# Index key and its swap in one weight slot, two narrow products in column groups, index columns only for tokens that are read

### Which function is being tuned?

```python
gk = log_sigmoid((h @ gk1) @ gk2 + gk_b) / 16          # gk1: 1024 x 16
q, k, v, qi, ki, wi = split(h @ w_in, ...)             # qi: 8 heads x 64, ki: 64, wi: 8 columns
qi = rope(qi);  ki = rope(rms_norm(ki, idx_k_norm));  wi = wi * 8 ** -0.5
raw = einsum('qhd,kd->qhk', qi_block, ki) * 64 ** -0.5
score = einsum('qhk,qh->qk', relu(raw), wi_block)
score = where(causal & (k_pos < 16), 1e30, score)      # meta keys are always taken
score = where(causal, score, -inf)
top_val, top_idx = top_k(score, 128)                   # the q block then attends to these keys only
```

### Which lines change?

First block: `gk1` leaves the weight stream (26 groups become 25). It is loaded beside the low-rank weights, 128 x 256 more in the same transfer, and multiplied in plain fp32 as eight products with 32 stationary columns, right after group 0's first eight. The four partial sums in the four strips are added by the next product, whose weights `gk2` are repeated in each strip.

DSA: 31 groups become 29. Own and swapped key share group 0 (64 columns each). `wi` is loaded during DA (128 x 256) by ScalarE's queue, scaled by the norm's gain on VectorE, and multiplied as eight column-grouped fp32 products with the unnormalised `h`, after group 2. The two key halves are multiplied by cosine and sine, and a new product with a 0/1 matrix `fold` adds them and doubles the result; a product with `fold8` turns and adds the index weights. Group 0 computes 512 columns in one part, groups 1 to 4 (the index queries) 400 columns in one part: the first 128 query tokens and the meta keys are never read. The numbers in `ROUNDS_AT` and `IDX_AT` are two lower, so their places among the queries, keys and values stay the same.

```diff
-N_IN1 = 26
+N_IN1 = 25
-N_DSA = 31
+N_DSA = 29
@@ PE, DSA
-    G_WI, G_QI, G_Q, G_K, G_V = 2, 3, 7, 15, 23
+    G_QI, G_Q, G_K, G_V = 1, 5, 13, 21
-            if g < G_WI:
-                pe.wait_ge(S["once_dve"], 3)
-            elif g == G_WI:
-                pe.wait_ge(S["once_dve"], 5)
+            if g < G_QI:
+                pe.wait_ge(S["once_dve"], 4)
             elif g < G_Q:
                 pe.wait_ge(S["rope_read"], 8 + (g - G_QI) // 2 + 1)
...
+        def index_weights():
+            pe.wait_ge(S["once_dve"], 2)
+            for k in range(KT):
+                r = slice(32 * (k % 4), 32 * (k % 4) + 32)
+                last = mm(psum[r, 5, 0:NL], wi_w[:, k, :], h[:, k, LATER], start=k < 4, stop=k >= 4)
+            last.then_inc(S["once_pe"], 1)
...
+        def index_key_folded():
+            pe.wait_ge(S["once_dve"], 7)
+            mm(psum[:, 7, 0:T1], fold[:, :], k_own, start=True, stop=True).then_inc(S["once_pe"], 1)
...
+            if g == 2:
+                index_weights()
             if g == 3:
+                index_key_folded()
                 index_weights_turned()
...
+        def dsa_parts(g):
+            return (KEYS_PART,) if g < G_QI else (LATER_PART,) if g < G_Q else ALL
+        KEYS_PART, LATER_PART = (META, T2), (P, T2)
@@ DVE, DSA, after norm_scale(4)
+        V.tensor_scalar(k_own, bank(0), col("idx_norm"), col("half_sign"), ALU.mult, ALU.mult)
+        st.link(V.tensor_tensor(k_rs, rs[:, KEYS], rs[:, KEYS], ALU.mult))
+        scale_tables()
...
+        st.did(V.tensor_tensor(k_rs[0:64], cosT[0:64, KEYS], k_inv[0:64], ALU.mult))
+        st.link(V.tensor_tensor(k_rs[64:P], sinT[64:P, KEYS], k_inv[64:P], ALU.mult))
         ve.wait_ge(S["once_pe"], 3)
+        V.tensor_tensor(wch[:, LATER], psum[:, 5, 0:NL], rs[:, LATER], ALU.mult).then_inc(S["once_dve"], 1)
+        ve.wait_ge(S["once_dve"], 4)
+        V.tensor_tensor(k_own, k_own, k_rs, ALU.mult).then_inc(S["once_dve"], 1)
+        rope(8, S_DSA, G_QI)
+        ve.wait_ge(S["once_pe"], 5)
+        V.tensor_copy(ki2[:, KEYS], bank(7)).then_inc(S["once_dve"], 1)
...
+        rope(9, S_DSA, G_QI + 2)
@@ PE, first block
         w = slot(S_IN1)
         for k in range(KT):
             pe.wait_ge(S["hn_ready"], k + 1)
-            last = mm(bank(0), w[:, k, :], h1[:, k, 1:T1 + 1], start=k == 0, stop=False)
+            mm(bank(0), w[:, k, :], h1[:, k, 1:T1 + 1], start=k == 0, stop=False)
+        pe.wait_ge(S["lora_in"], 16)
+        for k in range(KT):
+            r = slice(32 * (k % 4), 32 * (k % 4) + 32)
+            last = mm(psum[r, 1, :], gk1_w[:, k, :], h1[:, k, 1:T1 + 1], start=k < 4, stop=k >= 4)
         last.then_inc(S["slot_used"], 1)
...
-        for g in range(1, 8):
-            in1(g, g)
+        for g in range(1, 7):
+            in1(g + 1, g)
```

163 lines of the change are left out of this document (89 added, 74 removed).

### Where does the old version spend its time?

One profiled execution on the slowest core, in us unless ns is written; L12 is line 12 of the kernel. 1 busy time (PEld: TensorE's weight loads), 2 busy tenths in 40 slices (PEclk: granted clock), 3 DMA queues, 4 the chain that ended last, 5 costly groups with the idle time before them and its releaser, 6 DMA issues.

```text
span 1816.1 us, 33509 instructions
## 1 busy us (share of the span) xinstructions
PE 1729.2 (95%) x14497; PEld 1558.7 (86%) x14497; DVE 953.5 (53%) x1881; ACT 635.5 (35%) x1098; POOL 334.4 (18%) x454
## 2 busy tenths in 40 slices
PE   6999989979998899999999999999899999999997
PEld 3777779858996589999999999799668999999876
DVE  5237695445335865566552115687884555555003
ACT  3254442343114653222222222322584422222222
POOL 0001012001220012222222222122112222222221
PEclk9999979898998999999999999999999999999999
DMA  8521400126994038898898998789404888888995
GB/s 307 167 81 57 176 2 4 55 58 139 227 205 88 1 77 191 180 183 184 181 181 189 200 197 183 173 192 220 95 2 93 183 183 184 183 182 182 198 205 139
DMA packets 82373, 269.11 MB, mean 148 GB/s; under 512 B 11713, under 2 KB 14785, under 8 KB 82097
## 3 DMA queue, kind: packets, MB, share of 16 engines
q0 software_dynamic: 59616, 217.08, 57.0%
q1 hardware_dynamic: 18736, 44.22, 7.0%
q10 hardware_dynamic: 3872, 5.65, 1.1%
HBM read 254.84 MB, written 2.10 MB: 141 GB/s over the span
## 4 chain that ended last, share of the span: by engine, by line
PE 76%; DVE 6%; DMA 3%; issue 1%; ACT 1%; POOL 0%; ACTq 0%; DVEq 0%
PE banks L595 21%; PE banks L596 20%; PE banks L597 20%; PE banks L2048 3%; DMA w_lo<-in_weights 2%; PE banks L648 1%; PE banks L661 1%; DVE stat L1372 1%; PE banks L681 1%; PE banks L1807 1%; PE banks L1808 1%; PE banks L1809 1%; PE banks L724 1%; PE banks L926 1%; DMA w_hi<-in_weights 1%
## 5 line engine op out<-in xcount | busy, mean ns | idle before, releaser
L595 PE MATMUL banks<-hn_hi,w_hi 128*128 128x264 f32 (+1 forms) x2288 | 655.0, 286 | 16.1 <-DMA w_lo<-in_weights 15.3
L596 PE MATMUL banks<-hn_lo,w_hi 128*128 128x264 f32 (+1 forms) x2288 | 649.0, 284 | 0.0
L597 PE MATMUL banks<-hn_hi,w_lo 128*128 128x264 f32 (+1 forms) x2288 | 648.1, 283 | 0.0
L1023 ACT ACTIVATE w_lo<-w_hi 128x1024 fp32r<-128x1024 f32 x207 | 219.4, 1060 | 793.1 <-DMA w_hi<-in_weights 780.2
L595 PEld LDWEIGHTS banks<-hn_hi,w_hi 128*128 128x128 f32 x2288 | 432.6, 189 | 26.7 <-issue 22.3
L596 PEld LDWEIGHTS banks<-hn_lo,w_hi 128*128 128x128 f32 x2288 | 433.8, 190 | 0.2
L597 PEld LDWEIGHTS banks<-hn_hi,w_lo 128*128 128x128 f32 x2288 | 431.4, 189 | 0.0
L978 POOL DMA_DIRECT2D w_hi<-in_weights x207 | 115.6, 559 | 926.3 <-PE banks L597 850.7
L985 POOL DMA_DIRECT2D w_lo<-in_weights x207 | 182.9, 884 | 156.0 <-ACT w_lo L1023 148.3
L595 PE MATMUL banks<-a_hi,w_hi 128*128 128x264 f32 (+1 forms) x506 | 160.5, 317 | 2.1 <-DVE u_in L1541 0.8
L596 PE MATMUL banks<-a_lo,w_hi 128*128 128x264 f32 (+1 forms) x506 | 160.7, 318 | 0.0
(11 more groups left out here) (419 smaller groups left out, 2708.4 us busy)
## 6 DMA issues: line engine op xcount, KB each, us to landing
w_hi<-in_weights POOLq DMA_DIRECT2D x207, 512.0 KB, 5.1
w_lo<-in_weights POOLq DMA_DIRECT2D x207, 512.0 KB, 7.3
ring<-in_weights SPq DMA_DIRECT2D x50, 512.0 KB, 4.4
arena<-arena SPq DMA_DIRECT2D x80, 66.0 KB, 4.6
arena<-arena ACTq DMA_DIRECT2D x64, 66.0 KB, 5.0
arena<-in_gate_w SPq DMA_DIRECT2D x8, 512.0 KB, 3.5
h<-in_xT SPq DMA_DIRECT2D x2, 1024.0 KB, 6.3
arena<-in_alibi SPq DMA_DIRECT2D x1, 1024.0 KB, 6.9
```

Of the source, the lines that this page charges most:

```text
L595: mm(o, w[0][:, j, :], x[0][:, k, lo:hi], start=first, stop=False)
L596: mm(o, w[0][:, j, :], x[1][:, k, lo:hi], start=False, stop=False)
L597: ins_ = mm(o, w[1][:, j, :], x[0][:, k, lo:hi], start=False, stop=last)
L1023: nc.scalar.activation(split_at(n)[1], split_at(n)[0].bitcast(F32), ACT.Copy, scale=-1.0).then_inc(S["w_negated"], 1)
```

### How long did it take before?

| | |
|---|---|
| median of three runs | 1815.38 us |
| span of the profiled execution | 1816.1 us (its own time is not listed apart) |
| TensorE busy | 1729.2 us, 95% |
| VectorE busy | 953.5 us, 53% |
| ScalarE busy | 635.5 us, 35% |
| GpSimd busy | 334.4 us, 18% |
| loaded from HBM | 254.84 MB, 141 GB/s over the span |
| DSA projections | 1086.9 to 1290.5 us of the span |

### What did the forecast say?

TensorE, busy 95% of the span, was taken as the bound. From the profiled span, 1816.1 - 4.9 (first block) - 13.1 (DSA's front) = 1798.1; as that span lies 0.7 above the median, 1797.4 us, range 1793.0 to 1803.0.

### Faster or slower?

The kernel now needs 0.78% less time.

The changed kernel took 1799.07 us in the median of its four runs (1797.78 to 1806.52), the kernel before 1816.49 beside it (1813.02 to 1818.3). The ratio of the two is 0.9922, 95% interval 0.9897 to 0.9947. A second set of six runs on another occasion gave 1804.0 us (1800.69 to 1806.11) beside 1817.03, ratio 0.9925, interval 0.9905 to 0.9945. So the ratio repeats, 0.75 to 0.78% faster, 13.6 to 14.2 us, and the median does not: the first one came out at a gain of 17.4 us, the second at 13.0. The forecast was 18.0 us. Over all executions of this study the kernel before has a mean of 1817.3 us (64 executions) and the changed one 1802.5 (10), 14.8 less.

A forecast was written before the change was run, and what follows sets the result against it.

The forecast's parts named there:

- The prices of TensorE: Matmul times on TensorE: eight narrow products 1.92 us (512 columns) or 1.5 (400), a 400-column group 4.35.
- DSA's front: Stretch up to DSA's second rotary step: that step starts at 1116.4 instead of 1129.5, a gain of 13.1 us.
- the first block: One weight group of 5.59 us goes, narrow products come and partly fill a wait: a gain of 4.9 us.
- rival of serial products: Narrow products in both places run one after another instead of side by side: 7.8 us more, 1805; chance 3%.
- The weights: Rival: in DSA's front weight loads come 1.3 us late in each of five short slots, 6.5 in all, 1804; 7%.
- The selection: Rival: VectorE's top-key selection sets DSA's end, so only the first block's 4.9 us remain: 1810.5; chance 4%.
- The fold: At DSA's fold product TensorE, ready at 1108.5, waits 1.5 us for VectorE's key chain, which ends at 1110.0.
- the rival of 10%: At DSA's fold, VectorE's chain is 1.5 us faster or its reads no hindrance: 1795.5 us; chance 10%.
- the one priced at nothing: Narrower copies in DSA's first two rotary steps cost nothing; later places stay the same relative to the second step.
- a single short drop: TensorE's clock drops to 1.2 GHz once at DSA's fold, 2.9 us long, costing 1.5 us: 1799; chance 15%.
- The rival on the other side: The low clock after DSA's fold lasts over 36 us of dense groups, slower than before; 1817 with 40 us; 1%.

The follow-up runs named there:

- e4: Changed kernel with the eight narrow products of both places in one strip of output rows instead of four: 1807.96 us, ratio 0.9945 to the kernel before.
- after: The profiled execution of the changed kernel, with nothing else altered: 1798.56 us.
- e2: Kernel before with DSA's part of the change alone, first block as it was: 1804.17 us, ratio 0.9928.
- e9: Kernel before with the first block's part of the change alone, run a second time: 1816.83 us, ratio 1.0001.
- e11: Changed kernel with four of the last index queries' eight copies issued from ScalarE's queue instead of SyncE's: mean 1799.2 us.
- e3: Changed kernel with the index queries projected, rotated and scattered for all 528 tokens again: 1805.52 us, ratio 0.9938 to the kernel before.
- e6: Changed kernel with VectorE's index-key chain reordered, so that the key's last product comes sooner: mean 1798.7 us.
- e7: Changed kernel with VectorE's key chain reordered and four of the last index queries' eight copies on ScalarE's queue: 1796.5 us.
- e12: Repeat of e7, the changed kernel with both edits (reordered key chain, copies on two queues): mean 1797.7 us over the ten executions of both.
- e5: The changed kernel again, unaltered, in a second set of runs: 1804.0 us, ratio 0.9925 to the kernel before.
- e8: Changed kernel with the two narrow products of each strip issued one behind the other: 1804.01 us, ratio 0.9919 to the kernel before.
- e10: Kernel before with the first block's part alone, plus four of the last index queries' eight copies on ScalarE's queue: 1813.49 us, ratio 0.9982.
- e1: Kernel before with the first block's part of the change alone, first run: 1816.66 us, ratio 0.9999.

### Why was the prediction right, and where it was not?

**The prices of TensorE held.** 1.92 us for the narrow products, 1.55 where I took 1.5, 4.3 for a group of 400 columns where I took 4.35, 13.1 us for DSA's front, 5.0 for the first block where I took 4.9. e4 against after gives 3.7 times with four strips. The rival of serial products fell with the same rows, and e4 shows what it would have cost. The estimate worked out from the Trainium skill (TensorE: Matmul & The Clock Gate, Part 3, 2.38 times for three column tiles; 2.2 us) would have been 0.3 us too long.

**The weights were not late where I looked**: no wait for `w_lo` in DSA's front in after, and 12.8 us in the costliest group over the whole program against 15.3 before. They were late elsewhere, in some profiles and not in others, up to 2.8 us at a time (the rows with e2 and e9), and a late load delayed ScalarE's root in e11. **The selection** did not bind DSA (4.6 us at its end as before), and e3 shows that columns there are time.

**The fold** waited 0.9 us and the next group 0.2, where I had 1.5 and 0.1. VectorE's key product ended 14.14 us behind the start of the norm's reciprocal, and by my steps 14.16 (1095.84 to 1110.0); TensorE was ready later than I had it, because the small products and the norm sums each took a little more. Over the profiles with this order of the chain the wait is a spread, 0.7 to 2.6 us, and in e11 it was ScalarE's root that came late. A shorter wait, the rival of 10%, is by e6 worth 0.8 to 1.2 us in DSA's front. (1.5 us less would be 1795.9 by the forecast's own sum, not the 1795.5 given for it.)

**The step that failed** is the one priced at nothing: "400 instead of 528 columns in the first two rotary steps' copies on SyncE's queue, which is idle there", together with "From this step on the places of units, rounds and groups are the same as before relative to it". The copies are smaller, and their queue is idle, but they had no slack, and how long they take is not fixed (4.8 us for the last one before, 6.5 in after). What was a wait of 0.2 us before is 1.1 to 2.4 in every kernel with one queue that has either part of the change, and e7, e11 and e12 have none. In the sum this is 0.9 us of the profile of after. I had asked what the copies cost, not who waits for the last of them and with what margin.

**The clock** was in the forecast with a price that came out right by luck, and with the wrong weight. I gave a single short drop 1.5 us and 15%, at the fold. The price was read from a stretch that cut the drop off. In full, columns as in the earlier trace rows, it lasted 6.8 us and not 2.9:
```profile
1295.10:1301.90 6.80, 3.84 (x10) 1.47 (x10) 5.49 (x21) 3.17 (x12) 0.00 (x0) 0.50 0.30 59
```
The drops that came were of 3.4 us in dense groups, 1.5 us each, or of 6.8 in e11. The rival on the other side, 36 us in dense groups, is nowhere near. In the profiles such drops stand at four places, each present in some executions and not in others: at the head of the first block (2.4 us more in e3, e5 and e6, where block 1 took 76 us; 7.6 in e12), at the output projection of DA (1.5 us in e2, e8 and e10, each time 1.0 to 1.3 us behind a wait of 2.1 to 2.4 us for `w_lo`), behind the first index unit (1.5 us in e1, e6, e8, e9) and in the attention's loop (2.8 us in e1, e5, e6). After and e5 are one kernel, and their profiled executions lie 4.9 us apart: 2.5 of it in block 1, 2.9 in attention, 1.1 in DSA's front (of which 0.7 at the index unit), less 1.2 by an earlier head and small ones.
```profile
1272.00:1292.00 20.00, 13.19 (x87) 7.11 (x85) 17.27 (x62) 12.86 (x36) 1.45 (x2) 0.83 0.27 53
```
```profile
1276.00:1296.00 20.00, 14.67 (x69) 7.90 (x69) 15.11 (x57) 10.63 (x31) 0.25 (x1) 0.66 0.26 53
```
The attention's loop in after and in e5: 6.8 us at the lower level in the one, 13.7 in the other, and 69 matmuls against 87 in the same 20 us. The kernel before shows the same dependence by itself: of the 60 executions that list their clock, the 5 with a mean granted clock of 0.980 or 0.981 took 1809.9 to 1814.5 us, the 3 with 0.970 or 0.971 took 1822.9 to 1824.5.

**What stays open.** Kernels with the narrow products of the first block in four strips ran at a mean granted clock of 0.9718 to 0.9746 (after with e5, e1 with e9, e3, e6, e7 with e12, e8, e10, e11); those without, before, e2 and e4, at 0.9754 to 0.9763. About 10 us more of lower clock in the RWKV stage account for most of that (34.1 us from 221 us on in after and six more of these profiles, 30.7 in e1, but 23.9 in e12 as in before, e2 and e4, and 27.3 in e7 and e11). It is not free: from the log gates to the norm that closes the first block, the eight profiles with 30.7 us or more took 302.8 to 304.5 us, the four with 23.9 took 300.9 to 302.6, and e7 and e11 299.2 and 299.7. The longer drops at the head and in the attention cost more. Each stands in four of the eleven profiles with these products (e11's in the attention split in two) and in none of the three without, which is too few to say that they come with the change. Over the whole first block, from its first norm to its last, the eleven took 377.7 us on average (373.0 to 384.0), and before and e2 381.2 and 379.8, so by these profiles some 3 of the 5 us reach the second block. With the 3.2 us lost at the index unit, that leaves for e1 and e9 what the executions show, nothing that can be measured; but it rests on two profiles without the products. So of the 3.2 us that separate the forecast's 18.0 from the 14.8 of the means, 1 is the wait at the first index unit, and the rest is argued to be the clock. Whether the change brings those drops or chance does wasn't tried.

**The numbers.** 1797.4 us with a range of 1793 to 1803 held the first median, 1799.07, and the mean 1802.5; it did not hold the second median, 1804.0. The ratio of the forecast, 0.990, lies just inside the first measured interval and just outside the second. I also took the profiled span, 1816.1, for the profiled execution's time; of the three on record only 1817.6 fits it (1.8 us lie around the span of after). The forecast stands on the median by its working, so nothing followed from it.

### What carries over to other kernels?

Price a removed matmul by TensorE's own rows, then look at each transfer that somebody waits for and write down its margin, not its cost: a copy that lands 0.1 us ahead of its reader is on the critical path already. When an engine issues copies for another, look at what it does late for that, as ScalarE's negation in e10. Where TensorE stands on a wait of some 2 us in a dense stretch, count the wait and, more often than not, 1.5 to 3 us that the clock takes behind it. Do not add up profiled leads before checking that they arose where the change is: 3 us came and went here in stages with the same code. And read a gain of under 1% from the stretches of several profiled executions as well as from the median, since two medians of one kernel here lay 4.9 us apart.

### What did the runs show of the hardware that was not expected?

- Four strips of 32 output rows take plain fp32 products side by side, 3.6 to 3.7 times as fast as one strip, whatever their order in the program: 1.94 us when the two products of a strip are adjacent, 1.92 when they are four apart (e8, after), 7.06 in one strip (e4).
- Waits of TensorE of 1.8 to 2.6 us inside dense stretches were followed within 1.5 us by 3.4 to 6.8 us at the lower clock in DSA's front of e1, e6, e8, e9 and e11 and at DA's output projection of e2, e8 and e10, though the groups behind the wait were dense. Not always: in DSA's front of e3 (2.4 us) and e5 (1.8 us) and in the last FFN of before (2.8 us) and e6 (1.8 us) there is no drop. After the waits of 1.3 us and less in DSA's front no profile here has one. In all of them the dense groups ran at the full clock again after the drop. The Trainium skill (TensorE: Matmul & The Clock Gate, Part 1) has the low clock as the default that activity lifts, and these rows agree. That the wait makes the drop is argued from this order in time; no run changed a wait and nothing else.
- A copy of 50 KB inside SBUF took 3.1 us when the DMA engines had only one weight load to share and 6.5 us when it was issued 1.5 us behind the next load's release and 1.0 us behind the load into `w_lo`. Issuing four such copies held ScalarE itself: in e10 it began a negation 2.1 us behind the landing that it needed.
